# The last LayerNorm of a decoder layer, its weights applied by three engines instead of one

### What does this kernel compute?

```python
def layer_norm(x, gain=None, bias=None):
    xf = x.astype(jnp.float32)
    mu = jnp.mean(xf, axis=-1, keepdims=True)
    var = jnp.mean(jnp.square(xf - mu), axis=-1, keepdims=True)
    y = (xf - mu) * lax.rsqrt(var + LN_EPS)
    if gain is not None:
        y = y * gain.astype(jnp.float32) + bias.astype(jnp.float32)
    return y.astype(x.dtype)
...
    h = jax.nn.silu(jnp.dot(u2, w_ffn_gate)) * jnp.dot(u2, w_ffn_up)
    x = layer_norm(ALPHA * x + g2 * jnp.dot(h, w_ffn_down), ln2_gain, ln2_bias)
```

### Which lines change?

For tiles 0 to 7, VectorE does only the first pass (subtract the mean, multiply by the gain). ScalarE then scales the tile by the reciprocal root, and GpSimd adds the bias; the store waits for GpSimd. Tile 8 keeps both passes on VectorE. The second pass no longer writes a row sum, which nothing read.

```diff
         def pool_program(e):
-            pool = Lane(e, None, final)
+            pool = Lane(e, pool_done, final)
...
             du_in.up(e.dma_start(out=duR[:], in_=w5[21]), "all")
+            pool.wait_ge(lng2_in, "all")
+            for t in range(8):
+                pool.wait_ge(act_done, ("scaled", t))
+                pool.go(e.tensor_tensor(out=XR[:, t, :], in0=XR[:, t, :], in1=bias2[:], op=ALU.add), ("y", t))
...
             for t in range(9):
-                sp.wait_ge(dve_done, ("y", t))
+                sp.wait_ge(pool_done if t < 8 else dve_done, ("y", t))
                 y_out.up(e.dma_start(out=y_main[t], in_=XR[:, t, :]), "all")
...
+            def scale(t):
+                act.wait_ge(dve_done, ("gained", t))
+                act.go(e.activation(out=XR[:, t, :], in_=XR[:, t, :], func=AF.Copy, scale=ln[:, t % 2, 3:4]), ("scaled", t))
+
             for t in range(9):
                 act.wait_ge(dve_done, ("mean3", t))
...
                 act.step(e.activation(out=ln[:, t % 2, 3:4], in_=ln[:, t % 2, 2:3], func=AF.Sqrt, bias=eps_t[:, 0:1], scale=1.0), ("var3", t))
+                if t < 8:
+                    scale(t)
...
                 root(pp, 3)
-                affine(pp, XR[:, t, :], gain2, bias2, ("y", t))
+                X = XR[:, t, :]
+                dve.step(e.scalar_tensor_tensor(out=X, in0=X, scalar=ln[:, pp, 0:1], in1=gain2[:], op0=ALU.add, op1=ALU.mult), ("gained", t))
+                if t == 8:
+                    dve.step(e.scalar_tensor_tensor(out=X, in0=X, scalar=ln[:, pp, 3:4], in1=bias2[:], op0=ALU.mult, op1=ALU.add), ("y", t))
```

More of the change, by code:

```diff
@@ L215, in place @@
             return nc.alloc_sbuf_tensor_at(name, list(shape), dt, offset=off)
-        pe_done, act_done, dve_done = flag("pe_done"), flag("act_done"), flag("dve_done")
+        pe_done, act_done, dve_done, pool_done = flag("pe_done"), flag("act_done"), flag("dve_done"), flag("pool_done")
         ring_in = [landed(f"ring{i}_in") for i in range(NRING)]
```

### What did one profiled run look like?

The page is one execution under the profiler, slowest core; times in us unless marked ns, Lnnn a source line. Parts: engine busy times, 40 slices in busy tenths (PEclk is TensorE's granted clock), DMA queues, the critical chain, the costliest instruction groups (busy, mean ns, idle before and its releaser), DMA issues.

```text
span 2429.5 us, 34510 instructions; the slowest of 8 cores (2405.0 to 2429.5 us)
## 1 busy us (share of the span) xinstructions
PE 2086.8 (86%) x14124; PEld 1218.2 (50%) x14124; DVE 816.0 (34%) x1729; ACT 450.6 (19%) x963; POOL 89.0 (4%) x171
## 2 busy tenths in 40 slices
PE   1239998378899999998788999999999999799794
PEld 1225565246566566664344566544666644366441
DVE  1341145345564521223487111143111134111078
ACT  1320001135454411110255100000000000000011
POOL 0000000000000000000000000000000000000000
PEclk9999998678899999999899999999999999899897
DMA  8996494845454543346625843334433332633412
GB/s 154 217 191 104 75 155 69 128 81 91 88 108 89 127 82 53 62 78 120 158 105 127 234 100 64 67 52 70 87 70 70 66 56 35 104 70 70 104 53 103
DMA packets 36411, 239.15 MB, mean 98 GB/s; under 512 B 4896, under 2 KB 7872, under 8 KB 8512
## 3 DMA queue, kind: packets, MB, share of 16 engines
q0 software_dynamic: 24944, 171.58, 41.5%
q1 hardware_dynamic: 11312, 65.36, 8.6%
HBM read 388.18 MB, written 25.70 MB: 170 GB/s over the span
## 4 chain that ended last, share of the span: by engine, by line
PE 72%; DMA 11%; DVE 10%; ACT 3%; issue 2%; another core or an unknown queue 0%; SPq 0%; POOL 0%; DVEq 0%; ACTq 0%; POOLq 0%
PE ps L501 53%; PE ps L549 9%; PE ps L644 5%; DMA ring<-wa 4%; DMA bsl<-badar 2%; PE ps L764 2%; DMA ring<-wo 2%; DMA sink<-sinkd 1%; DMA ring<-w 1%; DVE tW L1164 1%; ACT P L841 1%; DVE XS L1182 1%; DVE XS L1180 1%; ACT zt L902 1%; DVE sx L1041 1%
## 5 line engine op out<-in xcount | busy, mean ns | idle before, releaser
L501 PE MATMUL ps<-mergedT,ring 128*128 128x384 bf16 x4224 | 692.6, 328 | 28.8 <-DMA ring<-w 17.7
L501 PEld LDWEIGHTS ps<-mergedT,ring 128*128 128x128 bf16 x4224 | 414.6, 98 | 306.2 <-issue 35.4
L501 PE MATMUL ps<-uT,ring 128*128 128x384 bf16 x1536 | 252.1, 326 | 0.0
L501 PE MATMUL ps<-ring,hT 128*128 128x512 bf16 x1152 | 249.0, 379 | 0.0
L549 PE MATMUL ps<-uT,ring 128*128 128x384 bf16 (+2 forms) x1248 | 215.3, 335 | 12.1 <-DVE uT L987 7.4
L501 PEld LDWEIGHTS ps<-uT,ring 128*128 128x128 bf16 x1536 | 150.2, 98 | 99.4 <-issue 0.2
L501 PEld LDWEIGHTS ps<-ring,hT 128*128 128x128 bf16 x1152 | 112.7, 98 | 135.7
L549 PEld LDWEIGHTS ps<-uT,ring 128*128 128x128 bf16 x1248 | 122.9, 99 | 104.1 <-issue 20.7
L644 PE MATMUL ps<-gluT,diag 128*128 128x384 bf16 (+1 forms) x744 | 143.2, 335 | 20.1 <-ACT mod L792 20.1
L1239 DVE TENSOR_TENSOR hT<-ps,tA 128x384 bf16<-128x384 f32 x66 | 36.8, 558 | 325.4 <-PE ps L501 318.7
L941 ACT ACTIVATE tA<-ps 128x384 f32<-128x384 f32 x66 | 32.5, 492 | 569.4 <-PE ps L501 569.4
(11 more groups left out here) (179 smaller groups left out, 1928.3 us busy)
## 6 DMA issues: line engine op xcount, KB each, us to landing
ring<-w POOLq DMA_DIRECT2D x78, 1024.0 KB, 10.1
ring<-wa POOLq DMA_DIRECT2D x48, 1024.0 KB, 12.3
ring<-wgt POOLq DMA_DIRECT2D x16, 1024.0 KB, 10.5
xs<-xin SPq DMA_DIRECT2D x10, 1024.0 KB, 14.9
XS<-xin SPq DMA_DIRECT2D x9, 1024.0 KB, 4.8
x1D<-XS SPq DMA_DIRECT2D x9, 1024.0 KB, 4.2
XR<-x1D SPq DMA_DIRECT2D x9, 1024.0 KB, 38.8
y_main<-XR SPq DMA_DIRECT2D x9, 1024.0 KB, 3.9
```

The costliest lines, as they stand in the source:

```text
L501: ins = e.matmul(out, lhsT=lhsT, rhs=rhs, start=(i == 0), stop=(i == len(pairs) - 1))
```

### What were the times without the change?

| | before |
|---|---|
| time, median of 3 | 2430.81 us (2428.3 to 2435.29) |
| profiled execution, time | 2431.38 us |
| its span, slowest core (core 2) | 2429.5 us |
| spans of the 8 cores | 2405.0 to 2429.5 us |
| TensorE busy | 2086.8 us (86%) |
| VectorE busy | 816.0 us (34%) |
| ScalarE busy | 450.6 us (19%) |
| GpSimd busy | 89.0 us (4%) |

### What was expected?

VectorE was taken to bound the last stage: 19.6 us saved by the dropped pass, outweighed by stalls behind GpSimd's slow add, net +7 to +18 us. Forecast 2440 us, range 2410 to 2450.

### What happened to the run time?

Change in run time: +0.40%.

| | before | after |
|---|---|---|
| time, median of the runs on the same chip | 2433.05 us | 2442.3 us |
| ratio after / before, 95% interval | | 1.0040 [1.0028, 1.0052] |
| span of the profiled execution, slowest core | 2429.5 us | 2439.0 us |
| VectorE's first product of the last stage starts at | 2317.67 us | 2316.69 us |
| from there to the end of the span | 111.8 us | 122.3 us |

The kernel became slower by 0.4%. All of it arises in the last stage: the stretch from VectorE's first product to the end is 10.5 us longer, while the stage was reached 1 us earlier in the profiled run.

A forecast was written before the change was run, and what follows sets the result against it.

The forecast's parts named there:

- VectorE paces the stage: Last stage: VectorE's steady tile takes 11.51 us almost without a gap, so whatever shortens it reaches the end.
- the pass taken out is worth 19.6 us: Last stage, VectorE's tiles 0 to 7: dropping the second full pass saves 8 x 2.45 = 19.6 us.
- ScalarE had the room: Last stage: ScalarE gets a pass like its 2.00 us square per tile and idles 9.09 us per tile, so it fits.
- the end of TensorE's matmuls: Last stage of the kernel before: TensorE's last matmuls end near 2396.1 us, while VectorE's residual sums go on until 2416.96.
- Exclusion by two SBUF reads: Last stage: GpSimd's add and VectorE's residual sums and weight passes, each reading two SBUF tensors, may exclude each other.
- exclusion with a slow add: Last stage: two-input instructions exclude each other and GpSimd's add is near 4.7 us; +7 to +18 us, chance about 0.6.
- The add's price: GpSimd's bias add in the last stage: between 2.35 us and 4.7 us; either fits in a tile.
- The stall of one tile: Last stage: for a 4.7 us add, a residual sum stalls 3.3 to 4.7 us per tile, likelier toward the shorter end.
- the number of tiles: Last stage: the stall was counted over eight tiles, 0 to 7.
- +7 to +18 us: Last stage: net change over eight tiles with exclusion and a 4.7 us add, from +0.85 to +2.25 us per tile.
- the other outcome: Last stage: the add runs beside VectorE without stalling it, all 19.6 us are saved, and the time is 2411 us.

### Why was the prediction right?

**The main cause.** GpSimd's add of 128x2048 f32 takes 4.50 us, and while it reads SBUF, a VectorE instruction that reads two SBUF tensors waits for its end. In the kernel after, the last residual sum of a tile starts 0.12 us behind the add and takes 4.93 us instead of 0.69. That is 4.24 us lost per tile, against 2.45 us saved by the pass taken out of VectorE's stream (19.6 us over eight tiles). VectorE sets the pace of this stage, so the tile period went from 11.51 to 13.26 us, and the kernel became 0.40% slower [0.28%, 0.52%], where 2440 us was forecast and 2442.3 us measured. With the residual product kept in PSUM, so that the residual sum reads one SBUF tensor only, the same adds beside it cost the sum nothing: it took 0.69 us, and the kernel 2412.24 us, against 2433.71 us for the kernel before beside it.

**VectorE paces the stage, and the pass taken out is worth 19.6 us: right.** With the add cut to 64 columns the kernel took 2411.85 us, and the stage was 111.8 - 92.2 = 19.6 us shorter than before. ScalarE had the room: its new pass takes 2.00 us in a period of 9 us or more. TensorE didn't become the limit either: in that run its last matmuls ended at 2389.67 us, and VectorE's last product started only at 2392.45. But that rests on a lead. There TensorE's groups of 12 matmuls started 2.59 us apart (2386.49 and 2389.08), four of them or 10.4 us a tile, more than VectorE's 9.08 us; VectorE's first product came 18.9 us behind TensorE's first matmul of the stage (2314.24 against 2295.38), its last only 2.8 us behind the last matmuls. By these figures a stage of more tiles would not have kept all of the saving; that was not run. One reading of the forecast was off: it put the end of TensorE's matmuls in the kernel before near 2396.1 us, from TensorE's busy time in a window. The sum doesn't use it, and the timeline has 2396.48 + 0.59 = 2397.07:

```profile
2396.48 0.59 PE L764 MATMUL ps<-duR,hT 128*128 128x512 bf16 x2
```

**Exclusion by two SBUF reads: right, and it was a judgement.** No row of the kernel before could show it, since GpSimd had had no elementwise work there; the forecast gave exclusion with a slow add about 0.6. What showed it: with GpSimd's add moved to a tile that no other engine touches, the residual sum still took 4.03 us, behind an add of 3.60 us; with two fills of 1.80 us each in place of the add, which write but read nothing, residual sums took 0.69 us inside both. So neither the shared tensor nor a busy GpSimd is the cause. The Trainium skill, "SBUF — State Buffer", under "Who interferes with whom", says the same: a VectorE instruction with two SBUF inputs contends with a GpSimd instruction that reads SBUF, and not with one that only writes it. All four experiments came out by that rule.

**The add's price: right.** It was put between 2.35 and 4.7 us, with the slow end for likelier; it took 4.50 us. The Trainium skill, "GPSIMD Engine Reference", section 3.1, gives 4.497 us for this shape, and the trace agrees.

**The stall of one tile and the number of tiles: two errors that nearly cancel.** The forecast took a stall in all eight tiles, each toward the short end of 3.3 to 4.7 us, because VectorE could get up to 1.4 us of other work done first; 2440 us holds about (2440 - 2430.81 + 19.6) / 8 = 3.6 us a tile. The add started 0.12 us ahead of the residual sum, which no row of the kernel before could tell, so VectorE did none, and the stall was 4.24 us. But only seven of the eight adds met a residual sum in that way. The eighth came 0.17 us behind the sum (2425.16 against 2424.99), and itself waited: it took 4.89 us. It then reached into the weight pass of the last tile, which took 3.18 us instead of 2.35. VectorE's timeline of the kernel after shows that end:

```profile
2424.99 0.69 DVE L1176 SCALAR_TENSOR_TENSOR XR<-XR,tW 128x512 f32<-128x512 f32 x1
...
2429.01 3.18 DVE L1283 SCALAR_TENSOR_TENSOR XR<-XR,ln,gain 128x2048 f32<-128x2048 f32 x1
```

The stalls measured are 7 x 4.24 + 0.83 = 30.5 us, and the forecast's about 28.8 us, so that it came so close is in part luck. Less the 19.6 us saved the sum is +10.9 us; the stage grew by 10.5 us. (With the fills in place of the add, where no residual sum is stretched, the one run's stage was 111.8 - 91.8 = 20.0 us shorter than before, and with that saving the sum is +10.5 us.) The forecast's +7 to +18 us held it. Its range of 2410 to 2450 us also held the other outcome, 2411 us without a stall, so the time alone would not have told the two apart; the durations do.

### What carries over to other kernels?

Before work goes from VectorE to GpSimd, look at what each VectorE instruction beside it reads. If GpSimd reads SBUF, a VectorE instruction with two SBUF inputs can wait for the whole of GpSimd's instruction, so here moving 2.45 us away cost 4.24 us. Keeping one operand of the VectorE instructions in PSUM removed the residual sum's wait here and turned a loss of 0.4% into a gain of 0.85%. Such a wait appears in the trace as a longer instruction and not as idle time: compare durations of one shape, one by one.

### What did the runs show of the hardware beyond that?

- The exclusion works both ways: the instruction that starts later waits. GpSimd's add took 4.89 us instead of 4.50 where a residual sum had started 0.17 us ahead of it. The last add was 0.39 us longer in two more runs, 3.99 us against 3.60 with one tensor as both inputs, and 0.71 us against 0.32 with 64 columns. With the residual product in PSUM, where the sum reads one SBUF tensor, it kept its 4.50 us.
- GpSimd's add with one tensor as both inputs took 3.60 us, and with two different tensors 4.50 us, for the same 128x2048 f32. Why was not tried.
- GpSimd filled 128x2048 f32 in 1.80 us, less than half of the time of the add.
- VectorE wrote its product back into the PSUM bank that it read and then read it from there, at the same speed as through SBUF: 0.70 us against 0.69 us for 128x512 f32, and 0.69 us for the residual sum in both forms.
